# A decoder layer on eight cores: the norm factors from one product with a matrix of ones, then logarithm and exponential on ScalarE

### What does this kernel compute?

```python
def rms_norm(x, g):
    xf = x.astype(jnp.float32)
    y = xf * lax.rsqrt(jnp.mean(xf * xf, axis=-1, keepdims=True) + EPS)
    return (y * g.astype(jnp.float32)).astype(x.dtype)
...
def swiglu(h, w1, w3, w2):
    return (jax.nn.silu(h @ w1) * (h @ w3)) @ w2
...
        x = x + 0.5 * swiglu(rms_norm(x, ffn1_norm[l]), ffn1_w1[l], ffn1_w3[l], ffn1_w2[l])

        h = rms_norm(x, mix_norm[l])
        z = h @ w_in[l]
        q, k, v, qi, ki, wi, u, g_attn, g_pool = jnp.split(z, SPLIT_POINTS, axis=-1)

        q = apply_rope(rms_norm(q.reshape(B, S, N_HEADS, HEAD_DIM), q_norm[l]), cos_h, sin_h)
        k = apply_rope(rms_norm(k, k_norm[l]), cos, sin)
        qi = apply_rope(qi.reshape(B, S, IDX_HEADS, IDX_DIM), cos_h, sin_h)
        ki = apply_rope(ki, cos, sin)
        y_attn = dsa_attention(q, k, v, qi, ki, wi, topk)   # the 256 best keys of an indexer, then softmax attention

        y_pool = multiscale_pool(u, pool_w[l], pool_b[l], pool_scale[l])

        merged = (jax.nn.sigmoid(g_attn) * (y_attn @ proj_attn[l])
                  + jax.nn.sigmoid(g_pool) * (y_pool @ proj_pool[l]))
        x = x + merged @ w_out[l]

        x = x + 0.5 * swiglu(rms_norm(x, ffn2_norm[l]), ffn2_w1[l], ffn2_w3[l], ffn2_w2[l])
```

### Which lines change?

The four float32 products that sum the squares of 128 tokens each over the partitions (one column out), the scaling on VectorE, the power -0.5 on GpSimd, the four products that spread the 512 factors over the partitions, and the copy on ScalarE are replaced. Now one float32 product of a 128x128 matrix of ones with the 128x512 sums leaves the sum of each token on all partitions, and ScalarE computes exp(-0.5 * ln(sum / 1024 + eps)) from the bank in two instructions. All five `ORDER` strings and `BANKS` are new. The tiles and semaphores of the old steps go. In the diff the strings, and the lines that only declare semaphores, are cut.

```diff
@@ -128,13 +128,12 @@
             for j in range(8):
                 need = [("wo", c, j)] if k else [("xl", c)]
                 yield need + ([("fs", fb, j - 2)] if j >= 2 else []), ("fs", fb, j), [("act", 0.62)] + ([("dve", 0.72)] if j else []), None
-            yield [("fs", fb, 7)], ("fr", fb), [("pe", 1.0), ("dve", 0.3), ("pool", 1.1)], (1, 1)
-            yield [("fr", fb)], ("fb", fb), [("pe", 1.5), ("act", 0.62)], (1, 1)
+            yield [("fs", fb, 7)], ("fr", fb), [("pe", 0.9), ("act", 1.3)], (1, 1)
...
@@ -149,10 +148,9 @@
             for j in range(8):
                 need = [("d", BLOCK_OF[0, c], j, 5)] + ([("p2", 4 * c - 1), ("i2", 4 * c - 1), ("q3", 4 * c - 1)] if c else [])
                 yield need + ([("ms", c, j - 2)] if j >= 2 else []), ("ms", c, j), [("act", 0.62)] + ([("dve", 0.72)] if j else []), None
-            yield [("ms", c, 7)], ("mr", c), [("pe", 1.0), ("dve", 0.3), ("pool", 1.1)], (1, 1)
-            yield [("mr", c)], ("mb", c), [("pe", 1.5), ("act", 0.62)], (1, 1)
+            yield [("ms", c, 7)], ("mr", c), [("pe", 0.9), ("act", 1.3)], (1, 1)
             for j in range(8):
-                need = [("mb", c)] + ([("wo", c - 2, 7)] if c >= 2 else [])
+                need = [("mr", c)] + ([("wo", c - 2, 7)] if c >= 2 else [])
...
-        onesf = keep("onesf", 1, F32)
+        onesf = keep("onesf", 128, F32)
...
-        ssb = keep("ssb", 48, F32)
-        rstd = keep("rstd", 48, F32)
...
@@ -602,20 +598,8 @@
                     fb, b = step[1:]
                     e.wait_ge(*summed(fb, 7))
                     take(b)
-                    for tl in range(4):
-                        mm = e.matmul(bank(b)[:, tl:tl + 1], lhsT=nacc[:, tl * 128:(tl + 1) * 128], rhs=onesf, start=True, stop=True)
-                    mm.then_inc(p_fr, 1)
-                    busy[b] = (v_fss, fb + 1)
-                elif kind == "fb":
-                    fb, b = step[1:]
-                    k, ch = BLOCKS[fb]
-                    e.wait_ge(g_frs, fb + 1)
-                    take(b)
-                    for tl in range(4):
-                        col = 32 * k + 4 * ch + tl
-                        mm = e.matmul(bank(b)[:, tl * 128:(tl + 1) * 128], lhsT=rstd[:, col:col + 1].to_broadcast([128, 128]), rhs=identf, start=True, stop=True)
-                    mm.then_inc(p_fb, 1)
-                    busy[b] = (a_frb, fb + 1)
+                    e.matmul(bank(b), lhsT=onesf, rhs=nacc, start=True, stop=True).then_inc(p_fr, 1)
+                    busy[b] = (a_fln, fb + 1)
                 elif kind == "u1":
                     n, half = step[1:]
                     fb, f = n // 22, n % 22
@@ -668,19 +652,8 @@
                     ch, b = step[1:]
                     e.wait_ge(v_ma, 7 * ch + 7)
                     take(b)
-                    for tl in range(4):
-                        mm = e.matmul(bank(b)[:, tl:tl + 1], lhsT=macc[:, tl * 128:(tl + 1) * 128], rhs=onesf, start=True, stop=True)
-                    mm.then_inc(p_mr, 1)
-                    busy[b] = (v_mss, ch + 1)
-                elif kind == "mb":
-                    ch, b = step[1:]
-                    e.wait_ge(g_mrs, ch + 1)
-                    take(b)
-                    for tl in range(4):
-                        col = 16 + 4 * ch + tl
-                        mm = e.matmul(bank(b)[:, tl * 128:(tl + 1) * 128], lhsT=rstd[:, col:col + 1].to_broadcast([128, 128]), rhs=identf, start=True, stop=True)
-                    mm.then_inc(p_mb, 1)
-                    busy[b] = (a_mrb, ch + 1)
+                    e.matmul(bank(b), lhsT=onesf, rhs=macc, start=True, stop=True).then_inc(p_mr, 1)
+                    busy[b] = (a_mln, ch + 1)
                 elif kind == "kv":
                     t, b = step[1:]
                     if t % 4 == 0:
@@ -872,10 +845,15 @@
                     else:
                         e.wait_ge(*summed(fb, j - 2))
                     e.activation(out=nsq[j % 2] if j else nacc, in_=x_part(k, c, j), func=AF.Square).then_inc(a_fsq, 1)
-                elif kind == "fb":
+                elif kind == "fr":
                     fb, b = step[1:]
-                    e.wait_ge(p_fb, fb + 1)
-                    e.activation(out=rawrb if fb in RAW else nrb, in_=bank(b), func=AF.Copy).then_inc(a_frb, 1)
+                    factor = rawrb if fb in RAW else nrb
+                    if fb == 0:
+                        e.wait_ge(d_cst, 16)
+                    e.wait_ge(p_fr, fb + 1)
+                    e.activation(out=factor, in_=bank(b), func=AF.Ln, bias=eps, scale=1.0 / D).then_inc(a_fln, 1)
+                    e.wait_ge(a_fln, fb + 1)
+                    e.activation(out=factor, in_=factor, func=AF.Exp, scale=-0.5).then_inc(a_frb, 1)
                 elif kind == "u1" and step[2] == 1:
                     n = step[1]
                     b = BANK["u1", n, 0][0]
@@ -903,10 +881,12 @@
                     elif j >= 3:
                         e.wait_ge(v_ma, 7 * c + j - 2)
                     e.activation(out=msq[j % 2] if j else macc, in_=x_part(0, c, j), func=AF.Square).then_inc(a_msq, 1)
-                elif kind == "mb":
+                elif kind == "mr":
                     c, b = step[1:]
-                    e.wait_ge(p_mb, c + 1)
-                    e.activation(out=mrb, in_=bank(b), func=AF.Copy).then_inc(a_mrb, 1)
+                    e.wait_ge(p_mr, c + 1)
+                    e.activation(out=mrb, in_=bank(b), func=AF.Ln, bias=eps, scale=1.0 / D).then_inc(a_mln, 1)
+                    e.wait_ge(a_mln, c + 1)
+                    e.activation(out=mrb, in_=mrb, func=AF.Exp, scale=-0.5).then_inc(a_mrb, 1)
                 elif kind == "kv":
                     t, b = step[1:]
                     e.wait_ge(p_kv, t + 1)
@@ -1092,12 +1072,6 @@
                     if j >= 2:
                         e.wait_ge(*summed(fb, j - 1))
                     e.tensor_tensor(out=nacc, in0=nacc, in1=nsq[j % 2], op=ALU.add).then_inc(v_fa, 1)
-                elif kind == "fr":
-                    fb, b = step[1:]
-                    k, ch = BLOCKS[fb]
-                    cols = slice(32 * k + 4 * ch, 32 * k + 4 * ch + 4)
-                    e.wait_ge(p_fr, fb + 1)
-                    e.tensor_scalar(out=ssb[:, cols], in0=bank(b, 4), scalar1=1.0 / D, scalar2=EPS, op0=ALU.mult, op1=ALU.add).then_inc(v_fss, 1)
                 elif kind == "ft":
                     fb, j = step[1:]
                     k, ch = BLOCKS[fb]
@@ -1159,11 +1133,6 @@
                     if j >= 2:
                         e.wait_ge(v_ma, 7 * ch + j - 1)
                     e.tensor_tensor(out=macc, in0=macc, in1=msq[j % 2], op=ALU.add).then_inc(v_ma, 1)
-                elif kind == "mr":
-                    ch, b = step[1:]
-                    cols = slice(16 + 4 * ch, 20 + 4 * ch)
-                    e.wait_ge(p_mr, ch + 1)
-                    e.tensor_scalar(out=ssb[:, cols], in0=bank(b, 4), scalar1=1.0 / D, scalar2=EPS, op0=ALU.mult, op1=ALU.add).then_inc(v_mss, 1)
                 elif kind == "mt":
                     ch, j = step[1:]
                     e.wait_ge(a_mrb, ch + 1)
@@ -1508,18 +1477,6 @@
                             e.wait_ge(p_wo, 8 * co + 2 * (o - 23) + 2)
                     piece = LOADS[j][0]
                     e.dma_start(out=mix_w(j), in_=mix_d[:, MIX_AT[piece]:MIX_AT[piece + 1]]).then_inc(d_mw[j % MW_SLOTS], 16)
-                elif kind == "fr":
-                    fb = step[1]
-                    k, ch = BLOCKS[fb]
-                    cols = slice(32 * k + 4 * ch, 32 * k + 4 * ch + 4)
-                    e.wait_ge(d_cst, 16)
-                    e.wait_ge(v_fss, fb + 1)
-                    e.tensor_tensor(out=rstd[:, cols], in0=ssb[:, cols], in1=mhalf[:, 0:4], op=ALU.pow).then_inc(g_frs, 1)
-                elif kind == "mr":
-                    ch = step[1]
-                    cols = slice(16 + 4 * ch, 20 + 4 * ch)
-                    e.wait_ge(v_mss, ch + 1)
-                    e.tensor_tensor(out=rstd[:, cols], in0=ssb[:, cols], in1=mhalf[:, 0:4], op=ALU.pow).then_inc(g_mrs, 1)
                 elif kind == "kd1":
                     ch = step[1]
                     e.wait_ge(v_ssk, ch + 1)
...
+    cst[:, 255] = EPS
```

More of the change, by code:

```diff
@@ L136, in ffn_input @@
             for j in range(8):
-                need = [("wo", c, j)] if fb in RAW and k else [("xl", c)] if fb in RAW else [("fb", fb)]
+                need = [("wo", c, j)] if fb in RAW and k else [("xl", c)] if fb in RAW else [("fr", fb)]
                 need += [("u3", 22 * fb - 1, 1)] if fb else []
@@ L320 @@
     "pe": (
[L321 to L332, removed]
@@ L333 @@
-        "eeeeeeeeeeeeeeeeeeeeeeeeeeeeeeee"
+        "eeeeeeedeeeeeeeeeeeeeeeeeeeeeeeeeeeeeeeeeeeeeeeeeeeeeeeeeeeeeeeeeeeeeeeeeeeeeeeeeeeeeeeeeeeeeeeeeeeeeeeeeeeeeeeeedeeeeeeeeeeeeeeeeeeeeeeeeeegeeeeeeeeg"
```

(66 more changed lines are left out.)

8 lines of the change are left out of this document (4 added, 4 removed).

### What does the profiler show before the change?

One profiled execution on the slowest core, in us unless ns is written; L12 is line 12 of the kernel. 1 busy time (PEld: TensorE's weight loads), 2 busy tenths in 40 slices (PEclk: granted clock), 3 DMA queues, 4 the chain that ended last, 5 costly groups with the idle time before them and its releaser, 6 DMA issues.

```text
span 1490.6 us, 25339 instructions; the slowest of 8 cores (1478.9 to 1490.6 us)
## 1 busy us (share of the span) xinstructions
PE 1440.4 (97%) x7088; PEld 631.2 (42%) x7088; DVE 1037.0 (70%) x1768; ACT 852.3 (57%) x1503; POOL 298.4 (20%) x484
## 2 busy tenths in 40 slices
PE   5999899999999999999999999999999999998999
...
DVE  4763687578889789888974547988899744445551
ACT  2211386436887756777776643688988586421210
POOL 2111122311211421221011331221111411110111
PEclk9999999999999999999999999999999999999999
...
DMA packets 63206, 221.65 MB, mean 149 GB/s; under 512 B 7136, under 2 KB 7392, under 8 KB 63072
## 3 DMA queue, kind: packets, MB, share of 16 engines
...
## 4 chain that ended last, share of the span: by engine, by line
PE 82%; DMA 8%; DVE 3%; issue 3%; ACT 3%; DVEq 0%; ACTq 0%; SPq 0%; POOL 0%; POOLq 0%
PE pp L633 19%; PE pp L645 19%; PE pp L661 16%; PE pp L807 7%; DMA fw<-ffn_up 6%; PE pp L829 3%; PE pp L714 3%; PE pp L794 3%; PE pp L842 3%; PE pp L760 2%; PE pp L782 2%; PE pp L741 1%; DMA fw<-ffn_down 1%; DMA xs<-x 1%; PE pp L693 1%
## 5 line engine op out<-in xcount | busy, mean ns | idle before, releaser
L633 PE MATMUL pp<-hT,fw 128*128 128x512 bf16 x1408 | 346.8, 382 | 27.7 <-DMA fw<-ffn_up 25.6
L645 PE MATMUL pp<-hT,fw 128*128 128x512 bf16 x1408 | 341.0, 379 | 0.6 <-ACT E L995 0.5
L661 PE MATMUL pp<-gT,fw 128*128 128x512 bf16 x1408 | 328.7, 380 | 3.0 <-DMA fw<-ffn_down 3.0
L633 PEld LDWEIGHTS pp<-hT,fw 128*128 128x128 bf16 x1408 | 133.0, 98 | 197.9 <-issue 51.4
L962 ACT ACTIVATE R<-pp,wabs 128x512 f32<-128x512 f32 (+3 forms) x304 | 180.5, 633 | 58.6 <-PE pp L761 37.7
L661 PEld LDWEIGHTS pp<-gT,fw 128*128 128x128 bf16 x1408 | 132.2, 98 | 170.8 <-issue 21.9
L645 PEld LDWEIGHTS pp<-hT,fw 128*128 128x128 bf16 x1408 | 134.1, 98 | 162.3 <-issue 10.1
L1483 POOL DMA_DIRECT2D fw<-ffn_up x176 | 96.5, 549 | 475.4 <-PE pp L645 387.4
L1312 DVE SCALAR_TENSOR_TENSOR sc<-R,wsgn,sc 128x512 f32<-128x512 f32 (+3 forms) x266 | 177.0, 679 | 16.1 <-ACT R L962 10.9
L1409 DVE TENSOR_TENSOR E<-E,mT 128x1024 bf16<-128x1024 bf16 x136 | 94.4, 700 | 66.4 <-ACT E L995 62.3
L994 ACT ACTIVATE E<-pp 128x512 bf16<-128x512 f32 x136 | 80.9, 595 | 91.2 <-PE pp L783 59.5
...
...
## 6 DMA issues: line engine op xcount, KB each, us to landing
...
```

The lines of the kernel that those rows point to most:

```text
L633: mm = e.matmul(bank(b), lhsT=wv[:, c, :], rhs=hT[:, c, :], start=c == 0, stop=c == 7)
L645: mm = e.matmul(bank(b), lhsT=wv[:, c, :], rhs=hT[:, c, :], start=c == 0, stop=c == 7)
L661: mm = e.matmul(bank(b), lhsT=fslot[i % FW_SLOTS][:, q % 16 * 128:q % 16 * 128 + 128], rhs=gT[:, f, :], start=f == 0, stop=f == 21)
```

### How fast was the old version?

| what | value |
|---|---|
| time, median | 1492.51 us |
| the profiled execution: its own time / its span | 1492.12 us / 1490.6 us |
| spans of the eight cores | 1478.9 to 1490.6 us |
| TensorE busy | 1440.4 us (97%) |
| VectorE busy | 1037.0 us (70%) |
| ScalarE busy | 852.3 us (57%) |
| GpSimd busy | 298.4 us (20%) |
| chain that ended last | PE 82%, DMA 8%, DVE 3%, issue 3%, ACT 3% |

### What was expected?

TensorE was taken to bound the kernel. From 1492.5 us, 13 us of its work was taken off, giving 1479.5 us, and 1.5 us given back for late ScalarE work: 1481 us, range 1470 to 1493 us.

### What happened to the run time?

Faster: a run takes 1.0% less time than it did.

The changed kernel takes 1477.62 us (four runs, 1476.43 to 1478.37), the kernel before on the same chip 1492.72 us: a ratio of 0.9896, 95% interval 0.9883 to 0.9909, or 15.1 us less. The profiled execution took 1477.73 us, with a span of 1475.6 us. In some executions the cores of one die show a lower granted clock and take longer; all times in this document are from the others. In the profiled executions the slowest core's span fell by 15.0 us and the mean of the eight cores by 12.5 us (1485.1 to 1472.6), as the cores now end closer together (1470.5 to 1475.6 us).

What follows compares the result with a forecast made beforehand.

Steps and rivals of the forecast that it cites:

- TensorE bounds the kernel, and a norm is worth what leaves its queue: Whole kernel: TensorE busy 1440.4 of 1490.6 us; changing the twelve norms saves what leaves its queue, unless ScalarE becomes late.
- it waited for weights nearly alone: TensorE's waits: nearly all for weight transfers, 25.6 us at a block's first product; old norm chain one wait of 0.8 us.
- 11.7 to 14.5 us saved, middle 13: TensorE, twelve norms: one-column products (11.7 us) go, broadcast products (13.0 us) become one new product of 10 to 13 us.
- All of it taken as time: Whole kernel: TensorE's middle saving of 13 us subtracted in full from 1492.5 us, giving 1479.5 us.
- Two or three table loads per norm, 30 to 46 us: ScalarE, norms: loads of 1.28 us if the logarithm's table is not the one silu or the exponential uses.
- some 7 us were forecast: ScalarE, norms: twelve copies exchanged for twelve logarithms and exponentials, some 7 us more work, table loads apart.
- Most hides, because the norm's factor is needed long after its squares: ScalarE, norms: most added work hides; it replaces a chain of two other engines about as long.
- The new orders of all engines I take as neutral, give or take some us: All engines: the new instruction orders were given no gain or loss beyond some us.
- ScalarE's lateness priced at 1.5 us: Whole kernel: 1.5 us given back to late ScalarE work, taking 1479.5 us to 1481 us.
- The rival, table loads in the attention stage make the work late, 1505 us: Attention, ScalarE 70 to 80% busy: late exponentials and score units give TensorE some 25 us of waits; no separate chance given.

### Why the time fell by 15 us, and where the prediction was right

The main cause: TensorE, which bounds the kernel, has 12.0 us less to do (the products of the twelve norms fell from 24.7 to 12.7 us of busy time), and new orders of all engines keep ScalarE's longer part of the norm from holding it up. Neither half does it alone. The new norm in the old orders took 1502.8 us, 10 us more than the kernel before; the old norm in the new orders, its steps placed by hand, 1495.95 us; both together 1477.62 us. That TensorE's products are on the path was shown by issuing each new product twice: 1484.99 us, 7.4 us more.

- **TensorE bounds the kernel, and a norm is worth what leaves its queue: right in kind.** It was 97% busy before and is after. That it waited for weights nearly alone was read too widely: such waits are 25.6 + 3.0 + 2.7 = 31.3 of its 50.2 us of idle time, and 15.5 us of them are the start of the kernel.
- **11.7 to 14.5 us saved, middle 13: right,** 12.0 us by the rows, with the new product at 12.7 us in the forecast 10 to 13 us (the upper end should read 24.7 - 10 = 14.7). From start to start it is 11.1 us.
- **All of it taken as time: too much.** With each new product issued twice, every one pushed the work behind it back by 0.86 us, but the time rose by 7.4 us and not 10.3 us. What is missing lies mostly in the first 340 us, which hold five of the twelve norms and where the DMA engines are busy 96% of the time: TensorE waits for weights there, and its clock falls behind these waits. The change itself shows it too: counting products other than the norms', the changed kernel starts its 1400th at 327.7 us, with five norms done, and the kernel before at 327.3 us. It gained nothing up to there. How much of this is waiting, how much the clock and how much the new orders was not separated. In the old orders the new product with a mere copy behind it was worth 4.3 us.
- **Two or three table loads per norm, 30 to 46 us: mis-sized.** There were 14 more loads, 18 us; logarithm and exponential share a table, and seven of the twelve logarithms needed a load. Four of the 14 come with the new orders, as with two scalings in place of logarithm and exponential 59 loads are left, as many as with the old norm in the new orders, against 55 in the kernel before. The second activation and the longer first one added 8.7 us where some 7 us were forecast.
- **"Most hides, because the norm's factor is needed long after its squares": true only in the new orders.** In them, taking logarithm and exponential away (two scalings in their place) brought 1.4 to 2.4 us. In the old orders it cost 14.8 us (1488.0 us with one copy, 1502.8 us with logarithm and exponential), of which 11.5 us came with the tables (1491.3 us with two scalings in their place). At the costliest place it was not the factor's own consumer that came late, but other work that ScalarE held up: at 609 us TensorE waited 0.95 us for the bank that the logarithm still had to read, then 2.24 us for an activation that stood behind a table load, the logarithm, the exponential and a load back, and its next eight products took 3.37 us instead of 1.73 us, at half the clock.
- **"The new orders of all engines I take as neutral, give or take some us": the step that failed.** With the new norm they are worth 1502.8 - 1477.6 = 25 us. With the old norm placed into them by hand they cost 3.7 us (1495.95 against 1492.29 us), so they pay only together with the new norm. The forecast of 1481 us came close in part by luck: this error was set against two others, TensorE's saving taken in full and ScalarE's lateness priced at 1.5 us.
- **The rival, table loads in the attention stage make the work late, 1505 us:** this is what the old orders show, at 1502.8 us. Had only the arithmetic been changed, it would have been the result.

The chip kept ScalarE's load at 1283 ns, as in the kernel before. By the Trainium skill, "ScalarE: Activation LUTs", section "What ACT_TABLE_LOAD costs", a switch costs 1283 ns and a drain on top, about 2.66 us in all. Here the two differ: the activation began 0.02 us after the end of the load (606.58 + 1.28 us against 607.87 us), so the measurement, 1.3 us per switch, decides.

What stays open: of the 25 us between the two orders with the new norm, 9 to 13 us are ScalarE's work hidden: the tables cost 11.5 us in the old orders and about 2 us in the new ones, and the second activation cost 3.3 us in the old orders and was not tried alone in the new ones. The other 12 us or more, and with them the 10.4 us between one copy in the old orders (1488.0 us) and the changed kernel (1477.6 us), are not explained by any experiment. The traces show two parts. The cores end closer together: from the one to the other the slowest core's span falls by 9.7 us and the mean of the eight by 6.4 us. And some waits are gone from the slowest core, such as 2.7 us for mixing weights and 2.6 us for probabilities in the kernel before, while others have come, such as 3.1 us for exponentials. Neither was tried by itself.
